# Hybrid RG-LRU and sparse-attention block: x's tiles 1 and 3 loaded from ScalarE's queue, tiles 0 and 2 from SyncE's

## Chip, cores and metric

One Trainium2 chip, all 8 cores. Each core computes 64 of the 512 tokens' outputs, and no core talks to another. The metric is the device time of the slowest core, in microseconds (us).

## What is computed

One layer of a hybrid block on x (512 x 1024, f32). Only the start matters here:

```python
mod = jax.nn.silu(c) @ w_ada + b_ada
shift, scale, gate = jnp.split(mod, 3, axis=-1)
h = rms_norm(x, norm_g) * (1.0 + scale[:, None, :]) + shift[:, None, :]
proj = h @ w_in
...
out = jnp.concatenate([y_lru, y_nsa], axis=-1) @ w_out
return x + gate[:, None, :] * out
```

Behind `proj` come a gated linear recurrence (y_lru), attention in three branches (y_nsa) and the output projection.

## The kernel before

The program is written by hand: one list of instructions for each engine, ordered by semaphores. Nothing is scheduled by a planner, so each engine does its work in the order of its list.

Loading. `sync_program` issues, in this order: `c_row` (4 KB), `cols` (54.5 KB of small columns), the four tiles of x (`xt[:, t, :]`, 128 tokens x 1024, 512 KB each, L233, semaphores `x_in[t]`), and then for each of 8 chunks of the width (k) two halves of `ada_w` (L239, 512 KB each, half 1 first) and `a_raw` (L242, 384 KB). Chunks 0 to 3 wait for no buffer. Everything goes out on SyncE's own queue. ScalarE's queue is used only for two parts of the output at the very end (L563).

The head of the kernel. ScalarE (`act_program`) computes the tanh of c's column (L343) and an exp, both from `cols`; then `square(0)` (L348: sum of squares of x's tile 0), the tanh for `c_b` (L361), `square(1)`, a table load and the root of both sums (L352), `square(2)`, its root, `square(3)`, its root, and then the scaling of tiles 2 and 3 (L357, `x_scale`, by halves). After the first half of both comes `h_parts(0)` (L384), which writes the first chunk of the modulated, normalised x transposed, `h_hi`.

DVE finishes `c_b` (L686), adds masks to biases, and then runs `normalise(0)`, `normalise(1)` (a reciprocal, L645, and the scaling of tiles 0 and 1, L649), the reciprocal for tile 2, `modulate(0, 1)` (L657, the product of the first half of ada_w[0] with c_b, summed), the reciprocal for tile 3, and `modulate(0, 0)` with the second half.

TensorE multiplies `c_row` up to all partitions (L958), turns x's tiles as they are scaled (L962), and starts the projections (L982) when `h_hi` of chunk 0 is there. `h_parts(0)` thus needs three things: all four tiles of x turned for chunk 0, and both halves of the modulation. From there on a_raw is split into a high and a low part, and each chunk takes 18 products of 128x128 by 128x512.

The lines around the change on ScalarE's side:

```python
        act.wait_ge(cols_in, 16)
        sc.activation(c_t[:], c_col, ACT.Tanh, scale=0.5).then_inc(c_tanh, 1)
        act.wait_ge(lam_ready, 1)
        sc.activation(lam_e[:], lam_abs[:], ACT.Exp, scale=-1.0).then_inc(lam_exp, 1)
        def square(t):
            act.wait_ge(x_in[t], 16)
            sc.activation(sq_out[t][:], xt[:, t, :], ACT.Square, accum_out=ss_x[:, t:t + 1]).then_inc(x_ss, 1)
```

Of the kernel before, what the change touches and what calls it, by code (L numbers as in the profile page):

```python
# [17 lines left out]
T = S // P  # L18
# [42 lines left out]
def build_program(nc):  # L61
    def dram(name, shape):
        return nc.dram_tensor(name, shape, F32, kind="ExternalInput").ap()

    x_rows, x_own = dram("x_rows", [T, P, D]), dram("x_own", [OWN, D])
# [16 lines left out]
    def sb(name, shape, at, dt=F32):  # L82
        return nc.alloc_sbuf_tensor_at(name, shape, dt, offset=at)
# [11 lines left out]
    xt = sb("xt", [P, T, D], r_x)  # L95
# [93 lines left out]
    def sem(name):  # L189
        return nc.alloc_semaphore(name)  # L190
# [4 lines left out]
    x_in, a_in = [[sem(f"{n}{i}") for i in range(4)] for n in ("x_in", "a_in")]  # L195
# [33 lines left out]
    def sync_program(sp):  # L229
        sp.dma_start(c_row[:], c_dram).then_inc(c_in, 16)  # L230
        sp.dma_start(cols[:], cols_dram).then_inc(cols_in, 16)
        for t in range(T):
            sp.dma_start(xt[:, t, :], x_rows[t]).then_inc(x_in[t], 16)  # L233
        for k in range(KC):

            if k >= ADA_SLOTS:
                sp.wait_ge(mod_step, 2 * (k - ADA_SLOTS + 1))
            for part in (1, 0):
                sp.dma_start(ada_w[k % ADA_SLOTS][:, part], ada[k, part]).then_inc(ada_in[k % ADA_SLOTS][part], 16)  # L239
            if k >= A_RAW:  # L240
                sp.wait_ge(a_lo_ready, k - A_RAW + 1)
            sp.dma_start(a_raw[k % A_RAW][:], w_a[k]).then_inc(a_in[k % A_RAW], 16)  # L242

        sp.wait_ge(x_ss, T)
        sp.wait_ge(c_mm, 1)
        for n in range(2):
            sp.dma_start(kv_raw[n][:].rearrange("p k n -> p (k n)"), w_kv[n]).then_inc(kv_in[n], 16)
        for n in range(2):
            sp.dma_start(q_w[n][:].rearrange("p k e n -> p (k e n)"), w_q[n]).then_inc(q_in[n], 16)
        sp.dma_start(bd[:].rearrange("p m c d -> p (m c d)"), bd_dram.rearrange("p m c d -> p (m c d)")).then_inc(bd_in, 16)  # L250
        sp.dma_start(w2[:], w2_dram).then_inc(w2_in, 16)
        sp.wait_ge(mod_step, 2 * (ADA_SLOTS + 1))
        sp.dma_start(zn_w[0][:].rearrange("p k n -> p (k n)"), w_z[0]).then_inc(zn_in[0], 16)
        sp.wait_ge(mod_step, 2 * (ADA_SLOTS + 2))
        sp.dma_start(gate_r[0][:].rearrange("p j n -> p (j n)"), gate_rows[0]).then_inc(gate_in[2], 16)

        sp.wait_ge(turned, KC)
        sp.dma_start(w1[0][:].rearrange("p j n -> p (j n)"), w1_dram[0]).then_inc(w1_in[0], 16)
        sp.wait_ge(mod_step, 2 * KC)
        sp.dma_start(w1[1][:].rearrange("p j n -> p (j n)"), w1_dram[1]).then_inc(w1_in[1], 16)  # L260
        sp.wait_ge(mod_step, 2 * KC + 2)
        sp.dma_start(zn_w[1][:].rearrange("p k n -> p (k n)"), w_z[1]).then_inc(zn_in[1], 16)
        sp.wait_ge(q_mm, 1)
        sp.dma_start(zl_w[0][:].rearrange("p k n -> p (k n)"), w_z[2]).then_inc(zl_in[0], 16)
        sp.wait_ge(kv_mm, T)
        sp.dma_start(gate_r[1][:].rearrange("p j n -> p (j n)"), gate_rows[1]).then_inc(gate_in[3], 16)
        sp.dma_start(zl_w[1][:].rearrange("p k n -> p (k n)"), w_z[3]).then_inc(zl_in[1], 16)
        sp.dma_start(gate_r[2][:].rearrange("p j n -> p (j n)"), gate_rows[2]).then_inc(gate_in[1], 16)
        sp.dma_start(gate_in_w[:].rearrange("p k n -> p (k n)"), gate_w).then_inc(gate_in[0], 16)
        for n in range(2):  # L270
            sp.dma_start(out_w[n][:].rearrange("p c n -> p (c n)"), w_o[n]).then_inc(out_in[n], 16)
        sp.wait_ge(z_mm, 1)
        for e in range(2):
            sp.dma_start(x_res[e * OWN:(e + 1) * OWN, :], x_own[:, e * 512:(e + 1) * 512]).then_inc(xres_in[e], 16)
        sp.wait_ge(hid_mm, 1)
        for e in range(2):
            sp.dma_start(bg_bc[e * OWN:(e + 1) * OWN, :], bg_dram[:, e * 512:(e + 1) * 512].broadcast_to([OWN, 512])).then_inc(bg_in, 16)
        for n in range(2, 4):
            sp.dma_start(out_w[n][:].rearrange("p c n -> p (c n)"), w_o[n]).then_inc(out_in[n], 16)
        for n in range(2):  # L280
            sp.wait_ge(res_ready, n + 1)
            sp.dma_start(out[:, n * 256:n * 256 + 256], res[0:OWN, n * 256:n * 256 + 256]).then_inc(stored, 16)
        sp.wait_ge(stored, 64)
# [54 lines left out]
    def act_program(act):  # L338
        sc = nc.scalar


        act.wait_ge(cols_in, 16)
        sc.activation(c_t[:], c_col, ACT.Tanh, scale=0.5).then_inc(c_tanh, 1)  # L343
        act.wait_ge(lam_ready, 1)
# [916 lines left out]
    with nc.Block() as block:  # L1261
        block.sync(sync_program)
        block.gpsimd(pool_program)
        block.scalar(act_program)
        block.vector(dve_program)
        block.tensor(pe_program)
# [86 lines left out]
```

## Time and profile before

| what | us |
|---|---|
| median of 3 runs | 133.39 |
| lowest and highest | 132.47, 148.29 |
| the profiled execution | 132.55 |
| its span, slowest core (core 7) | 130.8 |
| spans of the eight cores | 129.0 to 130.8 |
| busy in the span: TensorE, DVE, ScalarE, GpSimd | 115.7, 109.3, 89.6, 15.0 |

The span runs from the first to the last instruction of a core; the time of an execution is a little longer. Busy times overlap. The 16 transfer engines of the core moved 36.06 MB, 276 GB/s in the mean over the span. A number in square brackets behind a row of a timeline is the time that the engine sat idle before it, and what ended the wait.

### The profile page before, as it was taken

What the parts mean: (1) busy time and instruction counts of PE and PEld (TensorE: products, weight loads), DVE (VectorE), ACT (ScalarE), POOL (GpSimd) and SP (SyncE); (2) the same over time, 40 slices, a digit from 0 to 9 for tenths busy, and PEclk for the clock granted to TensorE, in tenths of its full rate; (3) what the DMA queues carried; (4) which work ended last, traced back from release to release, by engine and by line L of the source; (5) the groups of instructions that cost most, each with busy time, mean ns of one, the idle gap of its engine ahead of it and who ended that gap; (6) DMA issues with size and microseconds to landing.
All of it is one profiled execution on the core that took longest, in us unless ns stands there. A gap on an engine that the chain in (4) does not pass through costs nothing.

```text
span 130.8 us, 2043 instructions; the slowest of 8 cores (129.0 to 130.8 us)
## 1 busy us (share of the span) xinstructions
PE 115.7 (89%) x698; PEld 80.0 (61%) x698; DVE 109.3 (84%) x261; ACT 89.6 (69%) x170; POOL 15.0 (11%) x27
## 2 busy tenths in 40 slices
PE   2800769999999999999999999999999999999980
PEld 1200647888888888888857655666665666662650
DVE  4967789989998995649997998638998999998891
ACT  4089769574557627599357959999664699998600
POOL 6600000000000003910000000000980000000000
PEclk9999999999999999999999999999999999999999
DMA  2898999999999999999999998208999999996002
GB/s 35 194 289 278 334 334 357 328 326 319 341 306 339 360 357 316 310 304 326 365 356 336 338 321 318 103 0 276 276 233 311 326 358 336 302 357 283 3 0 80
DMA packets 7707, 36.06 MB, mean 276 GB/s; under 512 B 1041, under 2 KB 1425, under 8 KB 5394
## 3 DMA queue, kind: packets, MB, share of 16 engines
q1 hardware_dynamic: 7538, 35.81, 84.5%
q10 hardware_dynamic: 160, 0.13, 0.3%
q8 instruction: 5, 0.08, 0.3%
q14 instruction: 4, 0.03, 0.1%
HBM read 35.68 MB, written 0.26 MB: 275 GB/s over the span
## 4 chain that ended last, share of the span: by engine, by line
PE 68%; DVE 13%; DMA 9%; ACT 3%; SPq 3%; issue 2%; DVEq 0%; ACTq 0%
PE ps L982 27%; DMA ada_w<-ada 9%; PE ps L1028 6%; PE ps L1036 6%; PE ps L1029 6%; PE ps L1070 6%; PE ps L1083 5%; PE ps L1050 3%; PE ps L1059 3%; PE ps L1128 2%; DVE gate_r L779 2%; SPq L233 2%; DVE sc_sb L846 1%; PE ps L962 1%; DVE sc_sb L854 1%
## 5 line engine op out<-in xcount | busy, mean ns | idle before, releaser
L982 PE MATMUL ps<-h_hl,a_hi 128*128 128x512 f32 x96 | 24.9, 404 | 1.0 <-ACT h_hl L384 1.0
L982 PEld LDWEIGHTS ps<-h_hl,a_hi 128*128 128x128 f32 x96 | 18.7, 196 | 5.3 <-ACT h_hl L384 1.4
L657 DVE CUSTOM_DVE_ANT_0 ada_w<-ada_w,c_b,cols_sb 128x1024 f32<-128x1024 f32 x16 | 20.5, 1280 | 1.5 <-DMA ada_w<-ada 1.5
L982 PE MATMUL ps<-h_hl,a_lo 128*128 128x512 f32 x48 | 13.9, 420 | 0.0
L962 PE MATMUL ps<-ident,xt 128*128 128x128 f32 x32 | 6.6, 350 | 7.9 <-DVE xt L649 7.2
L1028 PE MATMUL ps<-kv_hi,h_hl 128*128 128x512 f32 x32 | 12.7, 397 | 0.0
L1029 PE MATMUL ps<-kv_hi,h_hl 128*128 128x512 f32 x32 | 12.5, 390 | 0.0
L962 PEld LDWEIGHTS ps<-ident,xt 128*128 128x128 f32 x32 | 4.9, 178 | 10.8 <-issue 8.7
L374 ACT ACTIVATE a_hi<-a_raw 128x768 fp32r<-128x768 f32 x6 | 5.1, 848 | 8.1 <-DMA a_raw<-w_a 8.1
L982 PEld LDWEIGHTS ps<-h_hl,a_lo 128*128 128x128 f32 x48 | 9.4, 203 | 2.0
L674 DVE TENSOR_TENSOR a_lo<-a_raw,a_hi 128x768 fp32r<-128x768 f32 x8 | 7.7, 959 | 1.0 <-ACT a_hi L374 0.7
L325 POOL TENSOR_SCALAR bias<-bias 64x512 f32<-64x512 f32 x2 | 3.0, 1489 | 45.3 <-DVE h_hl L679 45.2
L745 DVE SCALAR_TENSOR_TENSOR lru_h<-lru_x,cols_sb,lru_h 128x512 f32<-128x512 f32 x12 | 8.1, 744 | 0.0
L729 DVE TENSOR_TENSOR kv_lo<-kv_raw,kv_hi 128x2048 fp32r<-128x2048 f32 x2 | 4.6, 2292 | 4.2 <-ACT kv_hi L408 4.2
L1036 PE MATMUL ps<-kv_lo,h_hl 128*128 128x512 f32 x32 | 8.0, 397 | 0.0
L1028 PEld LDWEIGHTS ps<-kv_hi,h_hl 128*128 128x128 f32 x32 | 6.0, 188 | 2.8 <-issue 1.6
L493 ACT ACTIVATE sc_sb<-sc_sb,negmax 128x512 f32<-128x512 f32 x8 | 5.7, 720 | 2.8 <-DVE negmax L846 2.8
L384 ACT ACTIVATE h_hl<-ps,mod,s 128x512 fp32r<-128x512 f32 x6 | 4.7, 777 | 4.3 <-DVE mod L657 4.2
L1036 PEld LDWEIGHTS ps<-kv_lo,h_hl 128*128 128x128 f32 x32 | 5.9, 188 | 2.8 <-issue 1.6
L1184 PE MATMUL ps<-out_w,y 128*64 128x256 f32 (+1 forms) x48 | 7.4, 453 | 0.0
L779 DVE CUSTOM_DVE_ANT_0 gate_r<-gate_r,c_b 128x1024 f32<-128x1024 f32 x6 | 7.3, 1220 | 0.0
L1083 PE MATMUL ps<-w,cmp_x 128*62 128x256 f32 x64 | 7.3, 381 | 0.0
(219 smaller groups left out, 243.3 us busy)
## 6 DMA issues: line engine op xcount, KB each, us to landing
ada_w<-ada SPq DMA_DIRECT2D x16, 512.0 KB, 14.3
w<-w SPq DMA_DIRECT2D x2, 2048.0 KB, 31.6
out_w<-w_o SPq DMA_DIRECT2D x4, 1024.0 KB, 21.1
a_raw<-w_a SPq DMA_DIRECT2D x8, 384.0 KB, 15.1
gate_r<-gate_rows SPq DMA_DIRECT2D x3, 1024.0 KB, 16.7
q_w<-w_q SPq DMA_DIRECT2D x2, 1072.0 KB, 24.9
xt<-x_rows SPq DMA_DIRECT2D x4, 512.0 KB, 7.8
kv_raw<-w_kv SPq DMA_DIRECT2D x2, 1024.0 KB, 19.1
```

What stands on the lines that cost most here:

```text
L657: v.tensor_tensor_reduce(out=r[:, part], in0=r[:, part], in1=c_b[:], scale=0.5, scalar=b_col[:, part, k:k + 1], op0=ALU.mult, op1=ALU.add, ...
L674: v.tensor_tensor(a_lo[k % A_HL][:], a_raw[k % A_RAW][:], a_hi[k % A_HL][:].bitcast(F32), ALU.subtract).then_inc(a_lo_ready, 1)
L745: v.scalar_tensor_tensor(out=lru_h[:, ct, :], in0=lru_x[:, ct, i:i + S], scalar=cols_a[:, ct, R_CW + i:R_CW + i + 1], in1=lru_h[:, ct, :], ...
L779: v.tensor_tensor_reduce(out=gate_r[n][:, j], in0=gate_r[n][:, j], in1=c_b[:], scale=0.5, scalar=0.0, op0=ALU.mult, op1=ALU.add, accum_out ...
L962: return flip(bank(B_T[k if k < 4 else k % 2])[:, t * P:(t + 1) * P], xt[:, t, k * P:(k + 1) * P], ident[:])
L982: return mm(dst, w[k % A_HL][:, m * P:(m + 1) * P], h[:, k, :], start=start, stop=stop)
L1028: mm(dst, h_lo[:, k, tok], kv_hi[k // 4][:, k % 4, :], start=(k == 0), stop=False)
L1029: mm(dst, h_hi[:, k, tok], kv_hi[k // 4][:, k % 4, :], start=False, stop=False)
L1036: last = mm(dst, h_hi[:, k, tok], kv_lo[k // 4][:, k % 4, :], start=False, stop=(k == KC - 1))
L1070: last = mm(ps[e * HD:e * HD + HD, B_Z, 0:256], h_own[:, k, :], (zn_w, zl_w)[n][k // 4][:, k % 4, e * 256:(e + 1) * 256], start=(k == 0), ...
L1083: last = mm(ps[w * HD:w * HD + 2 * NCMP, B_HID, 0:HID], cmp_x[w][:, var, j8, KV * var:KV * (var + NCMP)], w1[w][:, j, :], start=(j == 0), ...
L1184: last = mm(ps[e * OWN:(e + 1) * OWN, dst, 0:count], y[:, c0 + ct, :], out_w[(c0 + ct) // 2][:, (c0 + ct) % 2, e * 512 + first:e * 512 + f ...
```

## The change

ScalarE issues the loads of x's tiles 1 and 3 as the first thing in its program, on its own queue. SyncE issues tiles 0 and 2 where it issued all four. Buffers, semaphores and all waits stay as they are.

```diff
     def sync_program(sp):
         sp.dma_start(c_row[:], c_dram).then_inc(c_in, 16)
         sp.dma_start(cols[:], cols_dram).then_inc(cols_in, 16)
-        for t in range(T):
+        for t in range(0, T, 2):
             sp.dma_start(xt[:, t, :], x_rows[t]).then_inc(x_in[t], 16)
         for k in range(KC):
...
         sc = nc.scalar
 
 
+        for t in range(1, T, 2):
+            act.dma_start(xt[:, t, :], x_rows[t]).then_inc(x_in[t], 16)
         act.wait_ge(cols_in, 16)
         sc.activation(c_t[:], c_col, ACT.Tanh, scale=0.5).then_inc(c_tanh, 1)
         act.wait_ge(lam_ready, 1)
```

## Rows read from the trace of the kernel before

**Rows 1.** The list of cores: span and mean granted clock of three of eight.

```profile
core 1: 129.5 us, clock 1.000
...
core 4: 129.2 us, clock 0.999
...
core 7: 130.8 us, clock 1.000
```

**Rows 2.** The chain that ended last, core 7: start us, us, what.

```profile
4.50 12.21 DMA ada_w<-ada
...
19.09 7.68 PE ps L982 x24
...
105.67 0.60 PE ps L1140 x4
```

**Rows 3.** Waits of TensorE, core 7, 19 to 106 us: total, times, longest.

```profile
PE ps L982 <- ACT h_hl L384: 1.0, 1, 1.0
```

**Rows 4.** Timeline of the head, core 7: start us, us, engine, line, op.

```profile
0.74 1.28 ACT L343 ACT_TABLE_LOAD   x1 [0.74 <-PEq L1349]
...
1.52 2.16 SPq L233 DMA_DIRECT2D xt<-x_rows  x4
...
3.03 0.21 ACT L343 ACTIVATE c_t<-cols_sb 128x8 f32<-128x8 f32 x1 [1.01 <-DMA cols_sb<-cols]
...
6.89 1.06 ACT L348 ACTIVATE sq_out<-xt 128x1024 f32<-128x1024 f32 x1 [3.45 <-DMA xt<-x_rows]
...
7.94 1.01 ACT L361 ACTIVATE c_b<-ps 128x1024 f32<-128x1024 f32 x1
...
9.20 1.06 ACT L348 ACTIVATE sq_out<-xt 128x1024 f32<-128x1024 f32 x1 [0.25 <-DMA xt<-x_rows]
...
12.14 0.16 DVE L645 RECIPROCAL rs_x<-root 128x1 f32<-128x1 f32 x1 [0.59 <-ACT root L352]
...
13.64 1.06 ACT L348 ACTIVATE sq_out<-xt 128x1024 f32<-128x1024 f32 x1 [0.23 <-DMA xt<-x_rows]
...
14.83 1.28 DVE L657 CUSTOM_DVE_ANT_0 ada_w<-ada_w,c_b,cols_sb 128x1024 f32<-128x1024 f32 x1 [0.80 <-DMA ada_w<-ada]
...
16.85 1.28 DVE L657 CUSTOM_DVE_ANT_0 ada_w<-ada_w,c_b,cols_sb 128x1024 f32<-128x1024 f32 x1 [0.53 <-DMA ada_w<-ada]
...
18.25 0.78 ACT L384 ACTIVATE h_hl<-ps,mod,s 128x512 fp32r<-128x512 f32 x1 [1.30 <-DVE mod L657]
```

**Rows 5.** Timeline of the same stretch on core 4.

```profile
9.76 1.06 ACT L348 ACTIVATE sq_out<-xt 128x1024 f32<-128x1024 f32 x1 [1.50 <-DMA xt<-x_rows]
...
12.51 1.04 ACT L348 ACTIVATE sq_out<-xt 128x1024 f32<-128x1024 f32 x1
...
13.88 1.04 ACT L348 ACTIVATE sq_out<-xt 128x1024 f32<-128x1024 f32 x1
14.51 1.27 DVE L657 CUSTOM_DVE_ANT_0 ada_w<-ada_w,c_b,cols_sb 128x1024 f32<-128x1024 f32 x1
...
17.37 0.78 ACT L384 ACTIVATE h_hl<-ps,mod,s 128x512 fp32r<-128x512 f32 x1 [0.76 <-PE ps L962]
```

**Rows 6.** Timeline, core 1: the first h_hi.

```profile
16.84 0.78 ACT L384 ACTIVATE h_hl<-ps,mod,s 128x512 fp32r<-128x512 f32 x1 [0.73 <-DVE mod L657]
```

**Rows 7.** Issues on both queues, core 7: ns min/median/max; x's time to landing.

```profile
L233 SPq DMA_DIRECT2D xt<-x_rows x4: 424/429/752, 1.5 to 2.9; - x4
...
DMA to landing us min/median/max: 5.3/7.8/10.7
...
L563 ACTq DMA_DIRECT2D out<-res x2: 509/534/559, 127.3 to 128.2; - x2
```

**Rows 8.** Windows, core 7: us, busy times, PEclk, DMA share, GB/s.

```profile
2.50:5.00 2.50, 2.50 (x3) 0.94 (x4) 2.10 (x21) 0.40 (x2) 1.99 (x6) 1.00 0.81 87
...
7.00:10.00 3.00, 0.00 (x0) 0.00 (x0) 1.87 (x8) 2.75 (x4) 0.00 (x0) 1.00 0.96 287
```

**Rows 9.** The queues: packets, MB, share of 16 engines.

```profile
q10 hardware_dynamic: 160, 0.13, 0.3%
```

## The prediction

> **What bounds the kernel now.** I read the list of cores first: the eight spans lie between 129.0 and 130.8 us, all at a granted clock of about 1.0, and core 7 is the slowest [rows 1]. Its profiled execution took 132.55 us, 1.75 us more than its span. Then the chain of waits in order of time: after the sync queue's issues it is the transfer of the second weight tile of chunk 0 (ada_w, part 0, issued by 4.50, used at 16.85), the DVE reduction on it, ScalarE's first h_hi at 18.25, and from 19.09 on TensorE without a break up to 106.3 [rows 2]. The waits of TensorE between 19 and 106 us confirm it: one wait, 1.0 us, and that is the one for the first h_hi [rows 3]. So the kernel has a head of 18 us, in which TensorE mostly idles, and a body that follows it rigidly. What the head gains or loses goes to the end one for one, and this shows across cores as well: first h_hi to last instruction is 130.8 - 18.25 = 112.55 us on core 7, 129.5 - 16.84 = 112.66 on core 1, 129.2 - 17.37 = 111.83 on core 4 [rows 1, 4 to 6].
>
> The change touches nothing but the head, so I read that as a timeline, of core 7 and of the core that differs most in when x's tiles land, core 4. Two chains meet in the first h_hi:
>
> The transfer chain: x (2 MB), then ada_w[0]'s two halves, all in one queue. DVE waits 0.80 us for the first half at 14.83 and 0.53 us for the second at 16.85; the second's reduction lets h_parts(0) start at 18.25, that is 1.40 us later [rows 4].
>
> The ScalarE chain: square(0) starts when x's tile 0 lands, at 6.89; c_b's tanh starts 1.05 us later (7.94); square(1) starts at 9.20, 0.25 of it waiting for tile 1. So without that wait square(1) starts 8.95 - 6.89 = 2.06 us after tile 0 [rows 4]. What follows square(1) can be read clean on core 4, where tile 1 came late (1.50 us of wait, square(1) at 9.76) and no transfer delayed what came after: table load, roots, squares 2 and 3, the two scalings, TensorE's turns and DVE's two reductions (the first at 14.51, no wait) put h_hi at 17.37, released by TensorE, so 17.37 - 9.76 = 7.61 us [rows 5]. On core 7 the ScalarE chain would give 9.20 + 7.61 = 16.81, against 18.25: it has 1.44 us of slack, and the transfer chain decides. On core 4 the slack is zero.
>
> **The change, step by step.** SyncE issues tiles 0 and 2 and no longer 1 and 3; one such issue takes 0.43 us, the last of the four 0.75 [rows 7]. SyncE therefore comes to ada_w 0.43 + 0.43 to 0.75 = 0.9 to 1.2 us earlier. I count this at nothing: the half that decides is issued by 4.50 and used only at 16.85 [rows 2], twelve microseconds in which it queues behind bytes ahead of it. Cover gone, it would be worth the 0.9 to 1.2 us.
>
> ScalarE gets two issues. The only ones of its queue in this trace, the output's, take 0.53 us each [rows 7]. The trace doesn't show whether its table load runs before or after them. Either way 0.74 + 1.28 + 2 x 0.53 = 3.1 us against c_t's start at 3.03 [rows 4], and behind c_t and lam_e ScalarE idles till 6.89, so it costs nothing; without that idle it would be 1.1 us.
>
> Tile 0 is the step that costs. Before, it was alone at the head of the one queue: issued from 1.52, used at 6.89. Now ScalarE's queue has tiles 1 and 3 pending at the same time, on the same engines, and these have nothing to spare: their busy share is 0.81 from 2.5 to 5 us (87 GB/s, the slow start), then 0.96 at 287 GB/s from 7 to 10 us [rows 8]. The trace of before shows no two loading queues together (ScalarE's moved 0.13 MB, at the end [rows 9]), so I bound tile 0's landing: 6.89 if the second queue doesn't disturb it, 13.64 if it comes last of the four [rows 4]. Between them I take 9.20, the time at which two tiles are in: if both queues are served in turn, tile 0 is done when two tiles' worth has moved, whichever started first.
>
> The Trainium skill, DMA: Bandwidth & Descriptors, section "Queues, rings and completion order", says that an engine alternates between the queues with work, a packet at a time. By that rule tile 0 lands at 9.20 and the sum is the one below; by the other end, 6.89, it is no change. Its section "Issuing engines are not separate DMA queues" says that issuing from more engines saves only issue time, which speaks against any gain here; no run shows it yet.
>
> Tile 1 comes no later than it did, tiles 2 and 3 by 13.64 (four tiles' worth). ScalarE then wants square(2) some 2.75 us and square(3) some 4.1 us after square(1) (9.76 to 12.51 and to 13.88 on core 4 [rows 5]), so at 14.0 and 15.4, and waits for neither. The ada_w halves stand behind the same bytes as before, so they land as before.
>
> The sum for core 7: 9.20 + 2.06 + 7.61 = 18.87 instead of 18.25, so +0.62. DVE fits under it: before its first reciprocal it idled 0.59 us [rows 4], 0.25 of that from square(1)'s wait, so 0.34 stays. For core 4: 9.76 + 2.06 + 7.61 = 19.43, and 19.43 + 111.83 = 131.3; core 7 gives 130.8 + 0.62 = 131.4. Execution: 132.55 + 0.62 = 133.2. The three runs shown have median 133.39 and lowest 132.47, so the profiled one is among the quick ones by 0.8 of the median; I put the forecast at 133.4, with 132.6 to 134.2 as its own range (tile 0 up to 0.8 us off each way).
>
> **Rivals.** (a) A gain, by one mechanism: the slow start begins earlier. ScalarE is free at 0.74, tile 0 was first asked for at 1.52 [rows 4], so the stream may start 0.78 us sooner. Two queues may also keep the engines fuller from 2.5 to 5 us, where 87 GB/s x 2.5 us = 0.22 MB moved; at 287 GB/s that takes 0.8 us, so up to 1.7 us is in it. It decides once tile 0 lands before 18.25 - 7.61 - 2.06 = 8.58. Then 18.25 falls by 0.3 to 1.1 after the ScalarE chain's limit: 132.55 - 0.8 = 131.8. For it: the rate in that stretch. Against: the stall looks like a latency at the start, not a shortage of requests, as four issues were out by 3.7.
>
> (b) ScalarE's queue goes first: tiles 1 and 3 pass tile 0, which comes third. Before, the median landing of 7.8 us is the mean of tile 1's (7.2) and tile 2's [rows 7], so tile 2's was 8.4 and the third tile in place at 10.9. Then 10.9 + 2.06 + 7.61 = 20.57, +2.3, so 134.9. For it: ScalarE's two issues are out by about 1.8, before tile 0's ends. Against: a queue that is served strictly ahead would be odd.
>
> (c) SyncE's queue is favoured, since much more stands in it (ada_w, a_raw): tile 1 comes at up to 13.64. Then 13.64 + 7.61 = 21.25, +3.0, so 135.6.
>
> (d) It does nothing that shows: the table load goes ahead of the issues, tile 1 is asked for at 2.02 instead of about 1.95, and tile 0 still lands nearly alone: 132.6 to 133.0.
>
> **How the numbers follow.** Forecast 0.47, (a) 0.27, (b) 0.12, (c) 0.05, (d) 0.09. The range runs from the middle of (a) to the edge of (b): 131.9 to 135.0. A change of 2% is 2.7 us, about what a measurement of this kernel tells from none. Faster by more needs (a) beyond its end: 0.02. Slower by more is (c) and the worst of (b): 0.06. The rest, 0.92, is within 2%.
>
> **What would show it.** Right: square(0) on core 7 at about 9.2 with a DMA wait of some 5.5 us, square(1) straight after c_b's tanh at 11.3 with no DMA wait, DVE's ada_w waits shrunk or gone, h_hi at about 18.9, released by TensorE or by DVE without a DMA behind it; the body unchanged at 112 to 112.7 us. Wrong: square(0) still before 7.5 (then the queues don't share as I think), h_hi before 18.25 with ada_w landing early (a), square(0) at 11 or later (b), a DMA wait of several us before square(1) (c), or a body that doesn't follow the head one for one.

## The result, and the profile after

The changed kernel takes 134.88 us in the median (134.63 lowest), the kernel before 133.3: a ratio of 1.0154, 95% interval 1.0109 to 1.02. It is slower by more than its measurement is uncertain, though by less than 2%; the ratio puts the loss at about 2.0 us. Some executions of either kernel near 150 us, in which the cores of a die run slower, are left out of every ratio. The profiled execution took 135.10 us, 2.55 more than the one before, and its slowest core is 5, at 133.3 us.

The chain that ended last, of the changed kernel on core 5, in order of time (start us, us, what):

```profile
1.54 9.57 DMA xt<-x_rows
11.13 1.15 ACT sq_out L350 x2
12.28 0.91 ACT c_b L363
...
14.33 1.28 ACT L354
...
18.65 0.62 ACT xt L359
19.32 1.34 PE ps L964 x5
20.68 0.79 ACT h_hl L386
21.51 7.67 PE ps L984 x24
```

Where the ada_w transfer stood [rows 2], there is now the load of x's tile 0: 9.57 us, and everything behind it is ScalarE's chain, with TensorE's turns of x in it. (The line numbers are two higher than before.) The body is unchanged: 133.3 - 20.68 = 112.6 us, as on core 7 before (112.55). The same head in the timeline of core 5, and under it the waits of TensorE from 21.5 to 108 us:

```profile
0.74 0.87 ACTq L343 DMA_DIRECT2D xt<-x_rows  x2
...
1.54 0.90 SPq L233 DMA_DIRECT2D xt<-x_rows  x2
1.64 1.28 ACT L345 ACT_TABLE_LOAD   x1 [1.64 <-PEq L1351]
...
7.50 0.21 ACT L345 ACTIVATE c_t<-cols_sb 128x8 f32<-128x8 f32 x1 [4.57 <-DMA cols_sb<-cols]
...
11.13 1.06 ACT L350 ACTIVATE sq_out<-xt 128x1024 f32<-128x1024 f32 x1 [3.23 <-DMA xt<-x_rows]
...
13.09 1.04 ACT L350 ACTIVATE sq_out<-xt 128x1024 f32<-128x1024 f32 x1
...
17.82 1.27 DVE L659 CUSTOM_DVE_ANT_0 ada_w<-ada_w,c_b,cols_sb 128x1024 f32<-128x1024 f32 x1
...
20.68 0.78 ACT L386 ACTIVATE h_hl<-ps,mod,s 128x512 fp32r<-128x512 f32 x1 [0.76 <-PE ps L964]
```

```profile
PE ps L984 <- ACT h_hl L386: 0.2, 1, 0.2
```

Against [rows 4]: square(0) starts at 11.13 instead of between 6 and 7.2, square(1) follows without a wait, DVE's first ada_w reduction waits for no transfer. And c_t, which started at 3.03, waits for cols until 7.50. On all eight cores the first h_hi comes 9.55 or 9.56 us after square(0)'s start; these starts lie between 8.47 and 11.13.

Which transfer came when can be read from the issues. On core 5, the two of ScalarE's queue and then the two of SyncE's, each with its times from issue to landing:

```profile
L343 ACTq DMA_DIRECT2D xt<-x_rows x2: 390/418/447, 0.7 to 1.2; - x2
...
DMA to landing us min/median/max: 5.2/6.4/7.6
...
L233 SPq DMA_DIRECT2D xt<-x_rows x2: 424/426/429, 1.5 to 2.0; - x2
...
DMA to landing us min/median/max: 9.6/10.1/10.6
```

So tile 1 lands at 0.7 + 5.2 = 5.9, tile 3 at 1.2 + 7.6 = 8.8, tile 0 at 1.5 + 9.6 = 11.1 and tile 2 at 12.6. Tile 0, needed first, is third. With cols, issued at 1.14 and landed at 7.5, this is also the order in which the five were issued over both queues. What the queues moved on this core (queue 1 is SyncE's, queue 10 ScalarE's; packets, MB, share) from the start to 4 us, from 4 to 6, from the start to 8, and from 6 to 7:

```profile
q10 hardware_dynamic: 113, 0.44, 43.6%
q1 hardware_dynamic: 25, 0.01, 1.4%
...
q10 hardware_dynamic: 105, 0.39, 81.0%
q1 hardware_dynamic: 113, 0.04, 8.0%
...
q10 hardware_dynamic: 285, 1.04, 50.3%
q1 hardware_dynamic: 222, 0.36, 16.8%
...
q10 hardware_dynamic: 51, 0.17, 55.1%
q1 hardware_dynamic: 20, 0.08, 32.2%
```

The first pair is a lead: ScalarE's queue had a tile from 0.74 us, SyncE's had cols from 1.14, and SyncE's was hardly served till 4 us. In the second pair the two queues moved nearly equal numbers, 105 and 113 (but 43 and 82 in the first of the two microseconds, 62 and 31 in the second, so not one for one). SyncE's were those of cols, 54.5 KB in 128 pieces of 436 bytes, and ScalarE's were of 4 KB. By 8 us nearly all of tiles 1 and 3 was through (1.04 MB), and of the other queue 0.36 MB. The last pair shows no even turns between tile 3 and tile 0 either: tile 0, issued 0.37 us behind tile 3, moved 0.08 MB against 0.17.

### The profile page after: what moved, and what is told of

Its sections match the earlier page's. It is cut to its first block, busy times and chain, and to the rows that moved or that the text cites. A ratio compares the mean times of both kernels' runs of the same rounds, so it can differ in the third digit from the quotient of the medians.

```text
span 133.3 us, 2043 instructions; the slowest of 8 cores (129.5 to 133.3 us)
## 1 busy us (share of the span) xinstructions
PE 115.5 (87%) x698; PEld 80.2 (60%) x698; DVE 108.6 (81%) x261; ACT 89.2 (67%) x170; POOL 15.7 (12%) x27
## 3 DMA queue, kind: packets, MB, share of 16 engines
q10 hardware_dynamic: 448, 1.18, 3.3%
## 4 chain that ended last, share of the span: by engine, by line
PE 67%; DVE 12%; ACT 9%; DMA 7%; issue 1%; SPq 1%; DVEq 0%; ACTq 0%
PE ps L984 26%; DMA xt<-x_rows 7%; PE ps L1030 6%; PE ps L1038 6%; PE ps L1031 5%; PE ps L1072 5%; PE ps L1085 5%; ACT sq_out L350 3%; PE ps L1052 3%; PE ps L1061 3%; PE ps L964 2%; PE ps L1130 2%; DVE gate_r L781 2%; DVE sc_sb L848 1%; DVE sc_sb L856 1%
## 6 DMA issues: line engine op xcount, KB each, us to landing
ada_w<-ada SPq DMA_DIRECT2D x16, 512.0 KB, 12.6
kv_raw<-w_kv SPq DMA_DIRECT2D x2, 1024.0 KB, 17.2
```

## The experiments

Below, "first h_hi" is the start of h_parts(0).

**The order of the squares.** On top of the change:

```diff
-        square(0)
+        square(1)
         act.wait_ge(c_mm, 1)
...
-        square(1)
+        square(0)
```

> The changed kernel with ScalarE's squares of tiles 1 and 0 exchanged (tile 1 first, as it lands first). Theory A, ScalarE's chain from tile 0's landing sets the first h_hi (it came 9.55 us after square(0)'s start on all eight cores): now only 7.6 us of work stand behind tile 0, so the first h_hi comes some 1.5 to 2 us earlier on every core, unless DVE, whose small columns also land late, becomes the limit; time 133.0 to 133.6, against 134.9 for the change as it was. Rival B, the late columns (cols at 3.4 to 6.3 us after issue instead of 1.9) or the weights set it: the time stays at 134.6 to 135.

Measured: 132.97 us, ratio to the kernel before 1.0006 (0.997 to 1.0042). By the time, which is uncertain by 0.5 us, the exchange of two lines gives the whole loss back. Core 7, the latest of the run:

```profile
7.39 0.21 ACT L345 ACTIVATE c_t<-cols_sb 128x8 f32<-128x8 f32 x1 [4.46 <-DMA cols_sb<-cols]
...
10.57 1.06 ACT L350 ACTIVATE sq_out<-xt 128x1024 f32<-128x1024 f32 x1 [0.83 <-DMA xt<-x_rows]
...
19.06 0.78 ACT L386 ACTIVATE h_hl<-ps,mod,s 128x512 fp32r<-128x512 f32 x1 [0.73 <-PE ps L964]
```

Tile 0 is still late (10.57), but now only 7.6 us of work stand behind it where the order allows (10.64 to 18.25 on core 4). On core 7 that would give 10.57 + 7.61 = 18.18; its 19.06 is 0.9 later, because here the late cols binds, 19.06 - 7.39 = 11.67, as on four more cores of this run. So theory A holds for the change, and part of rival B stands right behind it. Of the 2.8 us between the slowest spans of the two profiled executions, 133.3 and 130.5, the head has 20.68 - 19.06 = 1.6; the rest is in the body, which took 111.4 us on core 7 here, and no run shows why.

**The halves exchanged.** `range(1, T, 2)` on SyncE, `range(0, T, 2)` on ScalarE.

> The changed kernel with the halves exchanged: ScalarE issues tiles 0 and 2, SyncE tiles 1 and 3. Theory A, the queue that starts first and has no small packets gets its two tiles in first: tile 0 lands at 4.3 to 6, tile 2 at 6.5 to 9, tile 1 third at 8.5 to 11; square(1) then starts when tile 1 lands and not 2.06 us behind tile 0, so the first h_hi is about 2 us earlier than with the change: time 132.9 to 133.5, about that of the kernel before. Rival B, the loss comes from having two queues at all (more latency, less rate): time 134.5 to 135.2 as with the change.

Measured: 132.39 to 133.55 us, ratio 1.0004 (0.9965 to 1.0043). Two queues cost nothing by themselves that the time shows; which tile goes ahead does. On core 7 it is again cols that binds, 19.62 - 7.95 = 11.67:

```profile
7.95 0.21 ACT L345 ACTIVATE c_t<-cols_sb 128x8 f32<-128x8 f32 x1 [5.02 <-DMA cols_sb<-cols]
...
11.13 1.06 ACT L350 ACTIVATE sq_out<-xt 128x1024 f32<-128x1024 f32 x1 [0.83 <-DMA xt<-x_rows]
...
19.62 0.78 ACT L386 ACTIVATE h_hl<-ps,mod,s 128x512 fp32r<-128x512 f32 x1 [0.73 <-PE ps L964]
```

**Tile 0 alone on ScalarE's queue.** `range(1, T)` on SyncE, `range(1)` on ScalarE.

> ScalarE issues tile 0 alone, SyncE tiles 1, 2 and 3. Theory A: the order of landing is again 0, 1, 2, 3 with a start 0.8 us earlier; square(0) at 4.5 to 6, square(1) at 7.5 to 9.5, first h_hi 0.3 to 0.8 us earlier than in the kernel before, time 132.3 to 133.0. Rival B, two queues cost by themselves: 133.5 or more.

Measured: ratio 1.0031 (0.9992 to 1.0069): no gain, and for a reason that neither theory had. Core 3:

```profile
1.12 0.36 SPq L231 DMA_DIRECT2D cols_sb<-cols  x1
...
7.22 0.21 ACT L345 ACTIVATE c_t<-cols_sb 128x8 f32<-128x8 f32 x1 [4.79 <-DMA cols_sb<-cols]
7.53 1.04 ACT L350 ACTIVATE sq_out<-xt 128x1024 f32<-128x1024 f32 x1
```

Tile 0 had landed, and square(0) has no wait of its own: it stood behind c_t and the exp, which waited for cols. The first h_hi came at 18.89, again 11.67 us behind c_t (18.89 - 7.22; 11.67 or 11.68 also on cores 1, 4 and 7). That is a second chain from the small columns: exp, DVE's 16 small steps, c_b, the bias masks, the reciprocals and the reductions. In the kernel before it would end at 3.03 + 11.67 = 14.70, 3.6 us ahead of the need, and in the changed one at 7.50 + 11.67 = 19.17 against 20.68.

**cols behind tile 0, with one queue.** On top of the kernel before:

```diff
-        sp.dma_start(cols[:], cols_dram).then_inc(cols_in, 16)
         for t in range(T):
             sp.dma_start(xt[:, t, :], x_rows[t]).then_inc(x_in[t], 16)
+            if t == 0:
+                sp.dma_start(cols[:], cols_dram).then_inc(cols_in, 16)
```

> The kernel before, one queue, with cols issued behind tile 0 instead of ahead of it. Theory A, cols has a chain of its own, 11.67 us from c_t's start to the first h_hi (read in three runs with two queues): cols lands just behind tile 0 at 6.3 to 7.5 us, so the first h_hi comes at 18.0 to 19.2, and the time is 133.3 to 134.2, 0.5 to 1.3 more than before, with ScalarE's squares waiting for c_t. Rival B, the 11.67 us is a feature of two queues: tile 0 lands a little earlier than before, nothing else changes, 132.6 to 133.0.

Measured: c_t starts at 4.93 to 5.76, earlier than I had put it, and the first h_hi at 17.2 to 17.5. On the cores where cols came last the rule holds to a hundredth: 5.76 and 17.44 on core 6, 5.74 and 17.41 on core 1, 5.64 and 17.32 on core 2. So the 11.67 us belong to the kernel and not to two queues. The time rests on one run, 132.27 against 132.41 for the kernel before, and stays unclear.

**cols first on ScalarE's queue.** The change, and `act.dma_start(cols...)` ahead of tiles 1 and 3 instead of SyncE's.

> The changed kernel with the load of cols (128 packets of 436 bytes) moved from SyncE's queue, ahead of tile 0, to ScalarE's queue, ahead of tiles 1 and 3. Theory A, the engines alternate between the queues by packets, whatever their size: now the small packets stand against tile 0's large ones, tile 0 lands at 5.5 to 6.5 us, tiles 1 and 3 only at about 10 and 11; square(1) at 10 to 10.5, first h_hi near 18, time 133.3 to 134. Rival B, the engines serve the transfers in the order of issue, whichever queue: tile 0 comes second or third as before, 8.5 to 11, and the time stays near 134.9.

Its time rested on one run (132.86), so it was run once more:

> The earlier run with cols on ScalarE's queue ahead of tiles 1 and 3, once more, since its time was known from one undisturbed run only. Both queues start within 0.03 us and neither leads. Theory A: tile 0 at 6.3 to 7.6 as there, so the loss of the change is gone: time 0 to 0.5 us above the kernel before.

Measured: 132.04 us, ratio 0.9973 (0.9925 to 1.0021). Core 2 of the first run, with the landings of ScalarE's two tiles and then of SyncE's two:

```profile
0.75 0.39 ACTq L341 DMA_DIRECT2D cols_sb<-cols  x1
1.14 0.83 SPq L232 DMA_DIRECT2D xt<-x_rows  x2
1.17 0.93 ACTq L343 DMA_DIRECT2D xt<-x_rows  x2
...
7.45 1.06 ACT L350 ACTIVATE sq_out<-xt 128x1024 f32<-128x1024 f32 x1 [2.92 <-DMA xt<-x_rows]
...
DMA to landing us min/median/max: 8.1/9.5/10.9
...
DMA to landing us min/median/max: 6.3/8.5/10.8
```

Tiles 0 and 1 are issued together, 0.03 us apart, and cols is issued ahead of both. Tile 0 lands at 1.1 + 6.3 = 7.4, tile 1 at 1.2 + 8.1 = 9.3. With x split just as in the change, the loss is gone. I had expected 5.5 to 6.5 for tile 0 and about 10 for tile 1, from pairing small packets with tile 0's; both missed (6.3 to 7.6, and at most 9.2). Rival B gave the wrong time, since it put tile 0 second or third, but its rule, order of issue, fits the landings better: tile 0 was issued first of the four and lands first.

**ScalarE's tiles behind c_t.** The two issues moved below the first activation.

> The changed kernel, but ScalarE issues tiles 1 and 3 only after c_t, so once cols has landed (about 3.1 us): no head start, and no small packets of cols left to stand against theirs. Theory A, engines alternate by packets: only about 100 of tile 0's 128 packets are then left and each meets one of tile 1, so tile 0 lands at 7.7 to 8.6 us, the first h_hi comes 9.55 us later, 17.3 to 18.2, and the time is 132.9 to 133.5: within half a microsecond of the kernel before. Rival B, ScalarE's queue is served first whenever it has work: tile 0 lands third, at 10 or later, and the time is 134.5 or more. Rival C, order of issue: tile 0 undisturbed at 6 to 7, tile 1 only behind SyncE's tile 2 and more, square(1) waits several us.

Measured: 134.93 and 135.36 us, against 132.41 for the kernel before on that chip. My half microsecond was wrong. Core 1, its timeline and then its queues from 7 to 8 us and from 10 to 11:

```profile
6.20 1.06 ACT L350 ACTIVATE sq_out<-xt 128x1024 f32<-128x1024 f32 x1 [2.12 <-DMA xt<-x_rows]
...
12.89 1.06 ACT L350 ACTIVATE sq_out<-xt 128x1024 f32<-128x1024 f32 x1 [4.62 <-DMA xt<-x_rows]
...
q1 hardware_dynamic: 89, 0.32, 92.7%
q10 hardware_dynamic: 2, 0.01, 9.8%
...
q10 hardware_dynamic: 40, 0.16, 52.6%
q1 hardware_dynamic: 40, 0.16, 44.0%
```

Issued at 2.90, ScalarE's tiles moved nothing till after 7 us: SyncE's queue, which led this time, had moved 417 packets by 7 us and ScalarE's none. Tile 0 was not disturbed at all (6.20), tile 1 came at 12.89, and 7.61 us later the first h_hi, at 20.50. From 10 to 11 both run and move 40 packets each. This is rival C's prediction, order of issue, and it shows the lead in the other direction. The order is not strict: on six of the eight cores tile 1 overtook a half of ada_w that SyncE had issued 0.03 to 0.33 us before it.

**ScalarE's tiles behind a table load.** A dummy tanh of a constant ahead of the two issues.

> The changed kernel, but ScalarE first runs its table load (on a dummy tanh of a constant) and issues tiles 1 and 3 behind it, at about 2.3 us: 0.8 behind tile 0's issue instead of 0.8 ahead, with 0.6 us less delay than in the run that issued them behind c_t (2.9 us). Theory A, a queue that gets work later starts only when what the other queue held by then is through, and from there they alternate by packets: tile 0 undisturbed at 6.0 to 7.5 us, ScalarE's first packets at about 6.5, tile 1 at 10.5 to 11.8, first h_hi 7.6 behind it at 18.2 to 19.4, time 133.3 to 134.4, between the kernel before and the change. Rival B, the later queue always starves till the other is idle: tile 1 at 12.9 as there, 134.9 or more. Rival C, plain alternation from the issue on: tile 0 at about 8 to 9, tile 1 at about 9.5, time about 133.

Measured: ratio 1.0206 (1.006 to 1.0351), as with the change. The premise failed: the issues did not wait for the table load (1.28 us from 0.74) but went out at 1.06, right after DVE had written the constant that they were made to wait for. What the run does show is that a lead cut from 0.80 to 0.48 us loses as much: square(0) at 9.46 to 11.48. It also brought the issues of tile 3 (1.51) and tile 0 (1.54) together. Core 4, the landings of ScalarE's two tiles and then of SyncE's two:

```profile
DMA to landing us min/median/max: 4.7/6.2/7.7
...
DMA to landing us min/median/max: 8.0/8.4/8.8
```

Tile 3 lands at 1.5 + 7.7 = 9.2 and tile 0 at 1.5 + 8.0 = 9.5: on all cores they finish within 0.2 to 0.6 us of each other, which is what turns between the queues would give. In the change, with 0.37 us between the two issues, they land 1.4 to 2.4 us apart. The distance of the issues is not all of it, as tiles 0 and 1 in the run with cols first, also 0.03 us apart, landed 0.9 to 1.8 apart. Tile 0 is third here as in the change.

**cols alone on ScalarE's queue.** The kernel before, all of x on SyncE's queue.

> The kernel before with cols alone moved to ScalarE's queue; all of x stays with SyncE. Theory A: cols lands at 3 to 4 us, tile 0 is issued at 1.12 instead of 1.52 and meets only small packets, so it lands as before or up to 0.4 us earlier, 5.7 to 6.9; ada_w likewise. First h_hi 0 to 0.4 us earlier, time 132.4 to 132.9 against 132.9 before. Rival B, a second queue costs by itself: 133.5 or more.

Measured: 131.89 us, ratio 0.9964 (0.9934 to 0.9993), the only version that beats the kernel before beyond its interval. Its latest core, 5:

```profile
0.74 0.39 ACTq L341 DMA_DIRECT2D cols_sb<-cols  x1
1.11 2.24 SPq L232 DMA_DIRECT2D xt<-x_rows  x4
3.29 0.21 ACT L343 ACTIVATE c_t<-cols_sb 128x8 f32<-128x8 f32 x1 [0.85 <-DMA cols_sb<-cols]
```

The stream of x begins 0.4 us earlier, cols is not held up, and the first h_hi comes at 15.73 to 17.72, against 16.79 to 18.25.

**c_row and cols on ScalarE's queue.** As before, and c_row too, so that SyncE starts with tile 0.

> As the run with cols alone on ScalarE's queue, and c_row there too, ahead of cols, so that SyncE starts with tile 0 at 0.74. Theory A: tile 0 lands up to 0.8 us earlier than before, but cols, issued 0.4 us later than in the run beside it and against tile 0's packets from the start, lands at 4 to 5.5 us; both ahead of their limits, so the first h_hi comes 0.3 to 0.8 us earlier than before: 132.1 to 132.7. Rival B, as there: 133.5 or more. If cols should land beyond 6, its own chain (11.67 us to the first h_hi) takes the gain.

Measured: ratio 1.0199 (1.0161 to 1.0237). Core 2:

```profile
8.93 0.21 ACT L343 ACTIVATE c_t<-cols_sb 128x8 f32<-128x8 f32 x1 [5.93 <-DMA cols_sb<-cols]
...
20.61 0.78 ACT L384 ACTIVATE h_hl<-ps,mod,s 128x512 fp32r<-128x512 f32 x1 [0.73 <-DVE mod L657]
```

cols was issued at 1.31, behind tile 0 (0.74) and tile 1 (1.18) on the other queue, and landed at 8.9, behind both; issued first, as in the run above, it took till 3.3 at most. The first h_hi is 11.68 us behind it. Half a microsecond in the order of issue moved a transfer of 54.5 KB by over five, so the gain that I expected did not come; the caution at the end of the expectation named this case.

**Tile 3 alone on ScalarE's queue.**

> One part alone: ScalarE issues tile 3 at 0.74, SyncE tiles 0, 1 and 2. Theory A: tile 3, which is needed last, takes the lead and lands first, at about 5; cols' small packets stand against its packets and land at 4.5 to 6; tile 0 comes second, two tiles' worth, at 7.5 to 9, and tile 1 third at 9.7 to 11. First h_hi = the later of tile 0 + 9.6, tile 1 + 7.6 and cols + 11.7: 17.2 to 18.7; time 132.8 to 133.6, 0.3 to 0.9 above the kernel before. Rival B, no lead: tile 0 as before, time as before.

Measured: 132.24 and 133.69 us, unclear as a time. The places are near what was expected, by 0.4 us at most outside: c_t at 4.5 to 6.4, square(0) at 7.2 to 8.4, first h_hi 16.8 to 18.1. With one tile ahead of it, tile 0 is second and not third.

**The change again**, on the chip of the last runs:

> The changed kernel as it is, for its time on the same chip as the three beside it. Expected: ratio 1.012 to 1.02 against the kernel before, tile 0 third of the four on every core, first h_hi 9.55 us behind square(0)'s start.

Measured: 134.72 us, ratio 1.0187 (1.0074 to 1.0301); square(0) at 9.22 to 10.94, third of the four.

## Why the prediction was wrong

It forecast 133.4 us, in effect no change, and 0.62 us of loss by its sum. The measured loss is 2.55 us between the profiled executions and about 2.0 by the ratio. The time lies inside the range, close to its upper end, but it moved beyond its interval, which the forecast did not have. That it lies inside is owed to rival (b), to whose edge the range was drawn, and not to the sum.

- That the head decides: right. That the body follows one for one: right to about 1 us. It took 112.6 us on core 5, as on core 7 before, but 111.5 to 112.7 over the cores of the changed kernel. In the mean over the cores the first h_hi came 2.04 us later (17.30 before, 19.34 after) and the span grew by 1.6.
- SyncE's earlier ada_w for nothing: right. DVE's waits for it are gone, and the time got no better.
- ScalarE's issues for nothing: they took 0.87 us, the table load came behind them (1.64 to 2.92), and that would have left c_t at 3.1. What the step missed is that cols itself waits in the queue: 7.50. In the change this hides behind tile 0's chain by 1.5 us; in five of the experiments it set the first h_hi on four cores or more. My check of the small transfers stopped at ScalarE's own work.
- The chain behind tile 0, 2.06 + 7.61 = 9.67: measured 9.55 on every core. The mechanism and its length were right.
- Tile 0 at 9.20, "if both queues are served in turn, tile 0 is done when two tiles' worth has moved, whichever started first": this is the step that failed. It landed at 8.47 to 11.13, and on the core that sets the time at 11.13. With it the sum gives 11.13 + 9.67 = 20.80, against 20.68 measured. The start was not irrelevant: ScalarE's queue, 0.4 us ahead of cols and 0.8 ahead of tile 0, kept SyncE's nearly still until 4 us, and tile 0 landed behind all that either queue had been given before it: tile 1 (issued at 0.74), cols (1.14) and tile 3 (1.17). The step also left cols out, which has as many packets as a tile; whether these small packets delayed tile 0 is not shown.
- Rival (b), tile 0 third in place, at 10.9 and 134.9 us, is what happened (11.13 and 134.88), with a chance of 0.12. The argument against it, that strict service of one queue would be odd, missed that no strictness is needed: it is enough that tiles 1 and 3 are issued before tile 0.
- The Trainium skill, DMA: Bandwidth & Descriptors, section "Queues, rings and completion order", has each transfer engine take turns between the queues that have work, by packets of some 9 to 17 descriptors. The traces agree in part: in the run with the table load tiles 3 and 0, issued together, landed together (9.2 and 9.5), and in another both queues moved 40 of the profile's packets (one row of a tile each) from 10 to 11 us. They do not agree where one queue got its work later: ScalarE's, with tile 1 issued at 2.90, had moved nothing by 7 us, when SyncE's had moved 417 packets. Here the measurement decides. Of the section "Issuing engines are not separate DMA queues", that several issuing engines save only issue time, the trace shows that side too: 0.4 us of earlier issue is all that the best version has, 0.36% of the time.
- Rival (a), a gain from fuller engines at the start: from 2.5 to 5 us core 5 moved 229 GB/s, where core 7 had moved 87 before [rows 8] (windows as there):

```profile
2.50:5.00 2.50, 2.12 (x3) 1.10 (x4) 0.17 (x9) 0.43 (x1) 1.84 (x6) 1.00 0.81 229
```

  So bytes did come sooner, but they were those of tiles 1 and 3, and nothing waited for these.

Why tile 0 is third has a simpler account than a lead and small packets. In the profiled executions of the kernel before, of the changed one and of all the runs above, on all eight cores, cols and the four tiles landed in the order in which they were issued, whichever queue had them. In the change that order is tile 1, cols, tile 3, tile 0. The experiments show what the order costs; what inside the transfer engines makes it stays open, and no run tests the small packets apart from the order of issue.

## What to carry to other kernels

Moving a load to a second queue changes the order in which the loads land, more than their rate. Write down the order in which the data is needed, and compare with the order of issue over both queues together: in this kernel's runs the first loads landed in that order, each behind all that either queue had been given before. Small transfers that much depends on go out first of all, with nothing large issued ahead of them on either queue; of large ones, the tile needed first must be issued before the second queue's tiles.

## What the runs showed that I had not expected

- Loads land in their order of issue over both queues: cols and x's four tiles did so in every run. A second queue that gets work later may move nothing for microseconds: issued at 2.90, first packets after 7 us; cols issued at 1.31, behind two tiles on the other queue, landed at 8.9, and at 3.3 or less when it was issued at 0.74.
- While both queues run, 436-byte packets and 4 KB ones can go in like numbers, 113 to 105 in two microseconds (0.04 MB to 0.39), but not one for one: 82 to 43 in the first of them, 31 to 62 in the second.
- A transfer's issue on ScalarE does not wait for the table load before it in the program: it went out at 1.06 while the load ran from 0.74 to 2.02.
- The small columns have a chain of 11.67 us to the first h_hi, to within 0.02 us in five runs, on four to all eight of their cores, invisible in the kernel before, where it had 3.6 us of slack.
